# A mixture-of-experts loop on pairs of 64-row blocks in two column groups, plain fp32, with five weight slots

## The chip, the cores and the metric

The kernel runs on one core of a Trainium2 chip. The metric is device time in microseconds of one execution; lower is better. Times are the median of three runs.

## The reference

One layer of a diffusion backbone over 512 latent tokens of width 1024, with a 256-token context prefix. A mixer (an SSD branch, a Hyena branch, gates, projections) comes first, then a mixture of experts, each with its residual, and a final norm. Only the routed experts matter here:

```python
idx, w = route(xf, p['router_w'], p['router_bias'])    # 6 of 64 experts for each of 512 tokens
...
def expert_block(acc, blk):
    tok, wt, e = blk
    y = swiglu(xf[tok], e_gate[e], e_up[e], e_down[e])  # 1024 -> 256 (gate, up) -> 1024
    return acc.at[tok].add(y * wt[:, None]), None
```

The 3072 picks are sorted by expert and cut into blocks of rows of one expert. Everything is fp32. One expert has 2 MB of gate and up weights and 1 MB of down weights.

## The kernel before

The stages up to the router stand ahead of the expert loop, with waits between engines by semaphores. Then the shared expert is computed (L1594, L1611) while VectorE works out ranks and a slot for every pick. GpSimd writes 24 columns of picks into a table in DRAM (L1359), reads it back, and starts gathering rows.

The loop works on blocks of up to 128 rows of one expert, two halves of the block list in turn (u = 0, 1), each with its own weight buffers. For a block, by engine:

- GpSimd gathers the block's rows from `h2_rows` into `xg` (`gather_rows`, L1371, index copied by L1394) and adds the output rows into `token_outputs` with a scatter that accumulates (index L1400, scatter L1406). Rows of padding have an index out of bounds and are skipped.
- TensorE transposes the rows (`turn_rows`, L1131), forms gate and up for 256 hidden columns each as fp32r products of rounded parts and rests (`gate_up_half`, L1140 to L1142: three matmuls of 512 columns for each of eight k), transposes the hidden rows (`turn_hidden`, L1155) and multiplies by the down weights in plain fp32 (`down`, L1161: four matmuls; the trace has two records for each plain fp32 matmul).
- ScalarE rounds the weights (`round_weights`, L1147) and the transposed rows (L1166), applies SiLU (L1798) and copies half of the output out of PSUM (L1805).
- VectorE forms the rests (L1150, L1169), the hidden product (L2069), copies the hidden transposes (L2063) and the other half of the output (L2078).
- SyncE loads the weights of the next block's expert where it differs (`expert_dma`, L1247).

In TensorE's order a turn is: first half of gate and up of the next block, hidden transposes of this one, second half, row transposes of the block after, `down` of this one. GpSimd issues four gathers ahead of the loop; in the loop:

```python
pool.wait_ge(s_xt, i * 2 + u + 3)
...
gather_rows(u).then_inc(s_xg[u], 16)
...
pool.wait_ge(s_yea, i * 2 + u + 1)
pool.wait_ge(s_yeb, i * 2 + u + 1)
```

`s_xt` counts transposed row blocks, `s_yea` and `s_yeb` the two output copies. Each engine runs its instructions in the order written. After the loop SyncE reads the two token sums back (L1290, L1291), GpSimd adds them (L1416), and the residual and the final norm follow.

## Time and profile before

| | us |
|---|---|
| median of 3 runs | 1833.39 (1831.85 to 1833.98) |
| the profiled execution | 1827.1 |
| its span, first to last instruction | 1825.2 |
| TensorE busy | 1660.0 (91%) |
| VectorE, ScalarE, GpSimd busy | 935.1, 581.2, 475.7 |
| mean granted TensorE clock | 0.952 |
| moved by DMA | 291.12 MB, 160 GB/s over the span |

Busy time is the union of an engine's instructions over the span. A row of a group gives its line, engine, operation, shape and count, then busy time and the mean of one in ns, then the engine's idle time just before it and what ended it. Matmuls overlap in the trace, so the mean of one is longer than busy time divided by count. The granted clock is a share of 2.4 GHz.

### The profile page before, as it was taken

How to read it: one execution, taken by the hardware profiler on the slowest of the kernel's cores; microseconds unless marked ns; L12 is line 12 of the kernel's file. 1: busy time of each engine (PE TensorE's matmuls, PEld its weight loads, DVE VectorE, ACT ScalarE, POOL GpSimd, SP SyncE). 2: the span in 40 equal slices, each digit the busy share in tenths (PEclk: the TensorE clock that was granted, in tenths of full speed). 3: DMA queues.
4: the chain of work that ended last, by engine and by line, in shares of the span. 5: the costliest groups of instructions: out<-in, count | busy, mean ns of one | idle time of the engine just before them, and what ended most of it. 6: DMA issues, size and time to landing. Idle time of an engine off the chain costs nothing.

```text
span 1825.2 us, 19773 instructions
## 1 busy us (share of the span) xinstructions
PE 1660.0 (91%) x6391; PEld 1097.4 (60%) x6391; DVE 935.1 (51%) x1121; ACT 581.2 (32%) x708; POOL 475.7 (26%) x380
## 2 busy tenths in 40 slices
PE   5999898889999999999998987599999999999990
PEld 3555666544445888747543863466666766766670
DVE  1132256733123566535344353477767667676765
ACT  3333122222121211112000120255555555555552
POOL 0000155500011334200002104234343544334543
PEclk7999998889999999999999989799999999999995
DMA  7211011021121000016544303488999998879884
GB/s 309 74 47 46 24 27 66 1 74 72 69 75 52 12 7 12 1 64 248 215 161 146 156 35 122 167 289 285 335 330 332 327 333 285 270 264 330 292 280 147
DMA packets 53464, 291.12 MB, mean 160 GB/s; under 512 B 16714, under 2 KB 19762, under 8 KB 30888
## 3 DMA queue, kind: packets, MB, share of 16 engines
q1 hardware_dynamic: 31224, 257.98, 37.8%
q0 software_dynamic: 19296, 28.28, 6.5%
q10 hardware_dynamic: 2896, 4.20, 0.8%
q8 instruction: 32, 0.52, 0.1%
q14 instruction: 16, 0.13, 0.0%
HBM read 289.53 MB, written 39.96 MB: 181 GB/s over the span
## 4 chain that ended last, share of the span: by engine, by line
PE 41%; DMA 7%; DVE 6%; issue 3%; POOL 2%; ACT 2%; ACTq 0%; SPq 0%; DVEq 0%; POOLq 0%
PE ps L996 8%; PE ps L1161 7%; DMA arena<-in_w_gu 6%; PE ps L1140 5%; PE ps L1142 5%; PE ps L1141 5%; PE ps L1580 3%; PE ps L993 3%; PE ps L1131 2%; POOL slot_table L1359 1%; PE ps L1594 1%; DVE weight_parts_high L1150 1%; PE ps L877 1%; ACT weight_parts_high L1147 1%; PE ps L961 1%
## 5 line engine op out<-in xcount | busy, mean ns | idle before, releaser
L552 PE MATMUL ps<-arena 128*128 128x512 f32 (+1 forms) x736 | 291.0, 551 | 1.9 <-ACTq L515 1.9
L552 PEld LDWEIGHTS ps<-arena 128*128 128x128 f32 x736 | 138.5, 192 | 139.0 <-issue 133.2
L1161 PE MATMUL ps<-arena 128*128 128x512 f32 x480 | 215.9, 592 | 0.0
L1150 DVE TENSOR_TENSOR weight_parts_low<-arena,weight_parts_low 128x2048 fp32r<-128x2048 f32 x62 | 142.1, 2292 | 116.8 <-ACT weight_parts_low L1147 116.8
L1147 ACT CAST weight_parts_low<-arena 128x2048 fp32r<-128x2048 f32 x62 | 118.4, 1909 | 257.6 <-DMA arena<-in_w_gu 143.9
L1150 DVE TENSOR_TENSOR weight_parts_high<-arena,weight_parts_high 128x2048 fp32r<-128x2048 f32 x62 | 142.0, 2290 | 21.6 <-ACT weight_parts_high L1147 21.3
L996 PE MATMUL ps<-arena 128*128 128x512 f32 x352 | 152.7, 592 | 0.0
L624 DVE SCALAR_TENSOR_TENSOR arena<-ps,arena 128x511 f32<-128x511 f32 (+1 forms) x46 | 31.8, 691 | 216.2 <-ACT arena L596 216.2
L1406 POOL DMA_INDIRECT token_outputs<-arena x60 | 95.8, 1597 | 174.6 <-DVE arena L2078 166.8
L1161 PEld LDWEIGHTS ps<-arena 128*128 128x128 f32 x480 | 86.5, 190 | 86.1 <-issue 86.1
L877 PE MATMUL ps<-arena 128*128 128x256 f32 x512 | 119.9, 395 | 9.1 <-DVE arena L914 9.0
L1140 PE MATMUL ps<-weight_parts_low,rows_rounded 128*128 128x512 f32 x244 | 114.9, 471 | 5.8 <-DVE rows_rest L1169 4.1
L1147 ACT CAST weight_parts_high<-arena 128x2048 fp32r<-128x2048 f32 x62 | 118.0, 1903 | 0.0
L877 PEld LDWEIGHTS ps<-arena 128*128 128x128 f32 x512 | 100.9, 198 | 27.7 <-DVE arena L914 8.8
L996 PEld LDWEIGHTS ps<-arena 128*128 128x128 f32 x352 | 66.9, 190 | 79.9 <-issue 79.4
L1140 PE MATMUL ps<-weight_parts_high,rows_rounded 128*128 128x512 f32 x244 | 100.2, 411 | 0.0
L1142 PE MATMUL ps<-weight_parts_low,rows_rounded 128*128 128x512 f32 x244 | 96.7, 396 | 0.0
L1141 PE MATMUL ps<-weight_parts_low,rows_rest 128*128 128x512 f32 x244 | 96.3, 394 | 0.0
L1142 PE MATMUL ps<-weight_parts_high,rows_rounded 128*128 128x512 f32 x244 | 95.9, 393 | 0.0
L1141 PE MATMUL ps<-weight_parts_high,rows_rest 128*128 128x512 f32 x244 | 95.5, 391 | 0.0
L867 POOL TENSOR_TENSOR arena<-arena 128x1024 f32<-128x1024 f32 x8 | 18.8, 2349 | 277.0 <-DVE arena L862 277.0
L596 ACT ACTIVATE arena<-ps,arena 128x512 f32<-128x512 f32 (+1 forms) x46 | 33.5, 731 | 179.4 <-PE ps L552 177.1
(280 smaller groups left out, 2683.8 us busy)
## 6 DMA issues: line engine op xcount, KB each, us to landing
arena<-in_w_gu SPq DMA_DIRECT2D x53, 2048.0 KB, 11.3
arena<-in_w_down SPq DMA_DIRECT2D x52, 1024.0 KB, 7.0
arena<-in_w_in SPq DMA_DIRECT2D x30, 1024.0 KB, 4.8
arena<-in_ada SPq DMA_DIRECT2D x24, 1024.0 KB, 4.8
arena<-in_w_hy_out SPq DMA_DIRECT2D x4, 1024.0 KB, 4.7
arena<-in_w_ssm_out SPq DMA_DIRECT2D x4, 1024.0 KB, 4.8
arena<-in_w_o SPq DMA_DIRECT2D x4, 1024.0 KB, 4.8
arena<-token_outputs SPq DMA_DIRECT2D x8, 512.0 KB, 7.0
```

The lines of the kernel that those rows point to most:

```text
L552: mm = nc.tensor.matmul(bank(g % 4)[:, 0:n], ring[:, item % RING, k, c * P:(c + 1) * P], hT[:, k, t0:t0 + n], start=(k == 0), stop=(k == K ...
L877: mm = nc.tensor.matmul(bank(4 + 2 * ft + par)[:, cs * HQ:(cs + 1) * HQ], dft_f[:, cs, a, ft * P:(ft + 1) * P], src[:, a, :], start=(h == ...
L993: mm = nc.tensor.matmul(bank(4 + n % 4), t_parts[:, n % 2, a, k], h_parts[b][k // 2][:, k % 2], start=(k == 0 and a + b == 0), stop=(k == ...
L996: mm = nc.tensor.matmul(bank(4 + n % 4), ring[:, item % RING, k, c * P:(c + 1) * P], src[:, k, :], start=(k == 0), stop=(k == KD - 1))
L1140: nc.tensor.matmul(bank(u), x_round[:, u, kk, :], w[:, 0, k, :], start=(kk == 0), stop=False)
L1141: nc.tensor.matmul(bank(u), x_rest[:, u, kk, :], w[:, 0, k, :], start=False, stop=False)
L1142: mm = nc.tensor.matmul(bank(u), x_round[:, u, kk, :], w[:, 1, k, :], start=False, stop=(half == 1 and k == last))
L1147: return nc.scalar.copy(w_parts[half][:, 0], gu_w[:, u, half * (KD // 2):(half + 1) * (KD // 2), :])
L1150: return nc.vector.tensor_tensor(w_parts[half][:, 1], gu_w[:, u, half * (KD // 2):(half + 1) * (KD // 2), :], w_parts[half][:, 0].bitcast( ...
L1161: mm = nc.tensor.matmul(bank(5 + half), hhT[:, u, f, :], down_w[:, u, f, half * 512:(half + 1) * 512], start=(f == 0), stop=(f == 1))
L1406: nc.gpsimd.indirect_dma_start(out=y_dram[u], out_offset=bass.IndirectOffsetOnAxis(ap=idx_s[:, u], axis=0), in_=yo[:, u], in_offset=None, ...
L1580: mm = nc.tensor.matmul(bank(n % 4)[:, 0:W_CHUNK], mergedT[:, k, t * P:(t + 1) * P], ring[:, (AT_WO + j) % RING, k, :], start=(k == 0), st ...
```

## The change

The expert loop is written anew, and the tables that feed it:

- Blocks have up to 64 rows. Two consecutive blocks of the sorted list form a pair: 128 partitions in all, one gather and one scatter a pair. The output sums are one DRAM tensor of 1024 rows; the second block of a pair adds into its upper half.
- Gate and up, and down, are plain fp32 matmuls whose stationary operand has 64 columns (the block's rows): the first block of the pair fills output partitions 0 to 63, the second 64 to 127, two column groups of the array. Rounding and rests are gone.
- Each expert with rows (and experts 0 and 1 always) is loaded once, in order, into one of five slots of 3 MB each. TensorE reads the first block's weights from the slot at an offset from the table; for the second block ScalarE copies the gate and up weights (`copy_gu`) and VectorE the down weights (`copy_down`) to a fixed place.
- SyncE loads into a slot when the copies of the down weights (`s_bdn`) say it is free, and counts landed experts in `s_ready`.
- The table has four rows of 128 numbers: ready count and slot offset of each block, expert number, and the count at which a slot is free. VectorE works them out with small operations ahead of the shared expert's product; TensorE transposes four columns instead of one.
- GpSimd issues two gathers ahead of the loop, and a scatter also waits for the scatter before it. The wait for the stores of the shared output moves from the loop to ahead of it.
- The loads of the shared expert's weights move to an earlier place of SyncE's list; experts 0 and 1 are loaded ahead of the router's result.

```diff
@@ -36,10 +36,13 @@
 EG, TOPG = 8, 4
 SCALE_R = 2.5
 PAIR_STRIDE = 8
-PAD_PAIR = L * PAIR_STRIDE
-MAX_BLOCKS = E + (L * TOPK - E) // P
+PAD_PAIR = 2 * L * PAIR_STRIDE
+HB = P // 2
+MAX_BLOCKS = E + (L * TOPK - E) // HB
 NPAIR_IT = (MAX_BLOCKS + 1) // 2
-NBLK = 2 * NPAIR_IT + 2
+NBLK = NPAIR_IT + 2
+SLOTS, SLOT_LEN = 5, 3 * 2 * D
+PRELOADED = 2
 TWO_PI = 6.283185307179586
 TP_HI = 6.28125
...
@@ -1132,23 +1147,18 @@
                                          xg[:, u, k * P:(k + 1) * P], ident)
             mm.then_inc(s_xt, 1)
 
-        def gate_up_half(pe, u, half):
-
...
-        def round_weights(u, half):
-            return nc.scalar.copy(w_parts[half][:, 0], gu_w[:, u, half * (KD // 2):(half + 1) * (KD // 2), :])
-
-        def rest_weights(u, half):
-            return nc.vector.tensor_tensor(w_parts[half][:, 1], gu_w[:, u, half * (KD // 2):(half + 1) * (KD // 2), :],
-                                           w_parts[half][:, 0].bitcast(F32), ALU.subtract)
+        def gate_up(pe, u, p, off):
+
+            for k in range(KD):
+                if k % 4 == 0:
+                    pe.wait_ge(s_bgu, p * 2 + (k // 4 + 1))
+                nc.tensor.matmul(bank(u)[0:HB, :], xgT[:, u, k, 0:HB],
...
+                    mm.then_inc(s_half, 1)
 
         def turn_hidden(pe, u):
             for f in range(2):
@@ -1156,18 +1166,40 @@
                                          hh[:, u, f * P:(f + 1) * P], ident)
             mm.then_inc(s_th, 1)
 
-        def down(pe, u, half):
+        def down(pe, u, half, off):
+                at = ring_at + KD * 2 * DE + f * D + half * 512
+                nc.tensor.matmul(bank(5 + half)[0:HB, :], hhT[:, u, f, 0:HB], arena[:, bass.ds(off + at, 512)],
+                                 start=(f == 0), stop=(f == 1))
+                mm = nc.tensor.matmul(bank(5 + half)[HB:P, :], hhT[:, u, f, HB:P], down_b[:, f, cs],
                                       start=(f == 0), stop=(f == 1))
             mm.then_inc(s_ym, 1)
 
-        def round_rows(u):
-            return nc.scalar.copy(x_round[:, u], ps[:, 3:5, :].rearrange("p b (k n) -> p (b k) n", k=4))
-
-        def rest_rows(u):
-            return nc.vector.tensor_tensor(x_rest[:, u], ps[:, 3:5, :].rearrange("p b (k n) -> p (b k) n", k=4),
-                                           x_round[:, u].bitcast(F32), ALU.subtract)
+        def second_of(eng, p):
+
+            off = eng.value_load(table[0:1, bass.ds(p * 2 + (P + 1), 1)], min_val=0, max_val=(SLOTS - 1) * SLOT_LEN)
+            ready = eng.value_load(table[0:1, bass.ds(p * 2 + 1, 1)], min_val=1, max_val=E)
+            return off, ready
+
+        def copy_gu(off, half):
+            n = KD * DE
+            return nc.scalar.copy(gu_b.rearrange("p k n -> p (k n)")[:, half * n:(half + 1) * n],
+                                  arena[:, bass.ds(off + (ring_at + half * n), n)])
+
+        def copy_down(off):
+            return V.tensor_copy(down_b.rearrange("p f n -> p (f n)"),
+                                 arena[:, bass.ds(off + (ring_at + KD * 2 * DE), 2 * D)])
+
+        def copy_rows(u):
+            return nc.scalar.copy(xgT[:, u], ps[:, 3:5, :].rearrange("p b (k n) -> p (b k) n", k=4))
...
@@ -1230,65 +1262,72 @@
...
+            def load_expert(slot, e):
+                at = ring_at + slot * SLOT_LEN
+                sp.dma_start(arena[:, at:at + KD * 2 * DE],
+                             d["w_gu"][bass.ds(e, 1)].rearrange("a p k n -> p (a k n)")).then_inc(s_exp_l[slot], 16)
+                sp.dma_start(arena[:, at + KD * 2 * DE:at + SLOT_LEN],
+                             d["w_down"][bass.ds(e, 1)].rearrange("a p k n -> p (a k n)")).then_inc(s_exp_l[slot], 16)
+
             for t in range(LT_):
+                if t == LT_ - 1:
...
+            sp.wait_ge(s_dst, LT_)
+            sp.wait_ge(s_shy, 2 * LT_)
+            sp.sem_inc(s_pseen, 1)
...
+            for a in range(PRELOADED, SLOTS):
+                load_expert(a, nc.sync.value_load(table[0:1, 2 * P + a:2 * P + a + 1], min_val=0, max_val=E - 1))
+            for a in range(SLOTS):
+                sp.wait_ge(s_exp_l[a], 32)
+                sp.sem_inc(s_ready, 1)
+
+            def load_when_free(slot, a):
+
+                free = nc.sync.value_load(table[0:1, bass.ds(a + (3 * P - SLOTS), 1)], min_val=1,
+                                          max_val=NPAIR_IT + 3)
+                e = expert_at(a)
+                sp.wait_ge(s_bdn, free)
                 sp.sem_inc(s_pseen, 1)
+                load_expert(slot, e)
+
...
+            sp.wait_ge(s_bdn, free)
+            sp.sem_inc(s_pseen, 1)
+            load_expert(0, e)
+            with sp.Fori(1, 1 + (E - 1) // SLOTS) as i:
+                for u in range(SLOTS):
+
+                    with sp.If(i * SLOTS + (u + 1) < active_n):
+                        load_when_free((u + 1) % SLOTS, i * SLOTS + (u + 1))
+                    with sp.If(i * SLOTS + u < active_n):
+                        sp.wait_ge(s_exp_l[u], i * 32 + 32)
+                        sp.sem_inc(s_ready, 1)
+
...
@@ -1373,42 +1412,39 @@
+            for u in range(2):
+                nc.gpsimd.tensor_copy(idx_g[:, u], tokens[:, u:u + 1]).then_inc(s_pi, 1)
+                pool.wait_ge(s_pi, u + 1)
+                gather_rows(u).then_inc(s_xg[u], 16)
+            pool.wait_ge(s_yst, 16 * LT_)
...
+            with pool.Fori(0, NPAIR_IT // 2) as i:
                 for u in range(2):
...
-                        pool.wait_ge(s_xt, i * 2 + u + 3)
...
+                    with pool.If(i * 2 + u < pairs_n):
+
+                        pool.wait_ge(s_xt, i * 2 + u + 1)
+                        pool.wait_ge(s_xg[u], i * 16 + 16)
...
                         gather_rows(u).then_inc(s_xg[u], 16)
 
                         pool.wait_ge(s_sca[u], i * 16)
...
+                        pool.wait_ge(s_sca[1 - u], i * 16 + 16 * u)
                         pool.wait_ge(s_yea, i * 2 + u + 1)
                         pool.wait_ge(s_yeb, i * 2 + u + 1)
-                        pool.wait_ge(s_yst, 16 * LT_)
...
                         nc.gpsimd.indirect_dma_start(
-                            out=y_dram[u], out_offset=bass.IndirectOffsetOnAxis(ap=idx_s[:, u], axis=0),
-                            in_=yo[:, u], in_offset=None, bounds_check=L - 1,
+                            out=y_dram, out_offset=bass.IndirectOffsetOnAxis(ap=idx_s[:, u], axis=0),
+                            in_=yo[:, u], in_offset=None, bounds_check=2 * L - 1,
                             oob_is_err=False, compute_op=ALU.add).then_inc(s_sca[u], 16)
...
@@ -1604,48 +1640,54 @@
...
+            pe.wait_ge(s_xg[0], 16)
+            turn_rows(pe, 0)
+            pe.wait_ge(s_xea, 1)
...
+            gate_up(pe, 0, 0, nc.tensor.value_load(table[0:1, P:P + 1], min_val=0, max_val=(SLOTS - 1) * SLOT_LEN))
+            pe.wait_ge(s_xg[1], 16)
+            turn_rows(pe, 1)
+            with pe.Fori(0, NPAIR_IT // 2) as i:
+                for u in range(2):
+                    q = i * 2 + u
+                    with pe.If(q < pairs_n):
+                        with pe.If(q + 1 < pairs_n):
+                            off = slot_of(q + 1)
+                            ready = nc.tensor.value_load(table[0:1, bass.ds(q * 2 + 2, 1)], min_val=1, max_val=E)
+                            pe.wait_ge(s_xea, q + 2)
+                            pe.wait_ge(s_ready, ready)
+                            gate_up(pe, 1 - u, q + 1, off)
+                        pe.wait_ge(s_h, q + 1)
                         turn_hidden(pe, u)
+                        pe.wait_ge(s_xea, q + 2)
                         pe.wait_ge(s_xg[u], i * 16 + 32)
                         turn_rows(pe, u)
+                        off = slot_of(q)
+                        pe.wait_ge(s_hte, q + 1)
+                        pe.wait_ge(s_bdn, q + 2)
+                        pe.wait_ge(s_yea, q)
+                        down(pe, u, 0, off)
+                        pe.wait_ge(s_yeb, q)
+                        down(pe, u, 1, off)
...
@@ -1769,38 +1811,42 @@
...
+            def copy_second_gu(p):
+                off, ready = second_of(nc.scalar, p)
+                act.wait_ge(s_ready, ready)
+                for half in range(2):
+                    act.wait_ge(s_half, p * 2 + (half - 1))
+                    copy_gu(off, half).then_inc(s_bgu, 1)
+
...
+                    q = i * 2 + u
+                    with act.If(q < pairs_n):
+                        with act.If(q + 2 < pairs_n):
+                            copy_second_gu(q + 2)
+                        act.wait_ge(s_xt, q + 3)
+                        copy_rows(u).then_inc(s_xea, 1)
+                        with act.If(q + 1 < pairs_n):
+                            act.wait_ge(s_half, q * 2 + 4)
+                            silu_gate(1 - u).then_inc(s_sg, 1)
+                        act.wait_ge(s_ym, q * 2 + 1)
                         act.wait_ge(s_sca[u], i * 16)
                         nc.scalar.copy(yo[:, u, 0:512], bank(5)).then_inc(s_yea, 1)
...
@@ -1998,84 +2044,104 @@
...
+                        dve.wait_ge(s_ym, q * 2 + 2)
                         dve.wait_ge(s_sca[u], i * 16)
                         V.tensor_copy(yo[:, u, 512:1024], bank(6)).then_inc(s_yeb, 1)
+                        with dve.If(q + 1 < pairs_n):
+                            off, ready = second_of(nc.vector, q + 1)
+                            dve.wait_ge(s_ready, ready)
+                            dve.wait_ge(s_bgu, q * 2 + 4)
+                            copy_down(off).then_inc(s_bdn, 1)
+                            dve.wait_ge(s_sg, q + 2)
+                            hidden(1 - u, q + 1).then_inc(s_h, 1)
...
```

## Rows read from the trace of the kernel before

**Rows 1.** The page's first part: busy us, share of span, instructions.
```profile
PE 1660.0 (91%) x6391; PEld 1097.4 (60%) x6391; DVE 935.1 (51%) x1121; ACT 581.2 (32%) x708; POOL 475.7 (26%) x380
```

**Rows 2.** Windows: length, busy per engine (count), granted clock, DMA share, GB/s.
```profile
6.00:36.00 30.00, 16.29 (x134) 7.01 (x135) 3.58 (x7) 10.68 (x21) 0.00 (x0) 0.66 1.02 419
1171.85:1783.00 611.15, 606.59 (x2520) 420.08 (x2520) 430.06 (x361) 334.22 (x301) 262.04 (x239) 1.00 0.86 298
```

**Rows 3.** Timeline of one block late in the loop: start, length, engine, line.
```profile
1751.36 0.80 PE L1140 MATMUL ps<-weight_parts_low,rows_rounded 128*128 128x512 f32 x1
...
1753.58 0.68 DVE L2078 COPY arena<-ps 128x512 f32<-128x512 f32 x1
...
1755.14 1.60 POOL L1406 DMA_INDIRECT token_outputs<-arena  x1 [1.43 <-DVE arena L2078]
...
1757.51 1.04 PE L1131 MATMUL ps<-arena 128*128 128x128 f32 x8
...
1758.38 3.60 PE L1161 MATMUL ps<-arena 128*128 128x512 f32 x8
...
1760.31 1.05 POOL L1371 DMA_INDIRECT arena<-h_rows,arena  x1 [0.86 <-POOL arena L1394]
...
1761.42 0.80 PE L1140 MATMUL ps<-weight_parts_low,rows_rounded 128*128 128x512 f32 x1
```

**Rows 4.** Source lines L1371 (gather), L1406 (scatter), L1394: ns, issue to landing us.
```profile
DMA to landing us min/median/max: 2.2/6.6/11.6
...
L1406 POOL DMA_INDIRECT token_outputs<-arena x60: 1592/1596/1624, 1185.4 to 1785.8; - x60
...
DMA to landing us min/median/max: 4.2/10.3/13.7
...
L1394 POOL COPY arena<-arena x60: 180/612/2300, 1179.1 to 1779.3; 128x1 int32 x60
```

**Rows 5.** Source line L1247 (weight loads), and the timeline around the first load.
```profile
L1247 SPq DMA_DIRECT2D arena<-in_w_gu x53: 332/333/352, 1126.3 to 1754.0; - x53
...
DMA to landing us min/median/max: 4.7/8.9/14.5
...
1123.85 0.28 DVE L2033 CAST arena<-ps 1x128 int32<-1x128 f32 x1 [4.86 <-PE ps L1607]
...
1126.34 0.88 SPq L1247 DMA_DIRECT2D arena<-in_w_gu  x2
```

**Rows 6.** Groups of matmuls by shape.
```profile
L1161 PE MATMUL ps<-arena 128*128 128x512 f32 x480 | 215.9, 592 | 0.0
...
L1446 PE MATMUL ps<-arena 128*32 128x512 f32 x16 | 1.9, 598 | 0.0
```

**Rows 7.** Groups of ScalarE and VectorE in the loop, and L1829.
```profile
L1147 ACT CAST weight_parts_low<-arena 128x2048 fp32r<-128x2048 f32 x62 | 118.4, 1909 | 257.6 <-DMA arena<-in_w_gu 143.9 <-PE ps L1142 74.5 <-DVE arena L2040 39.2
...
L1150 DVE TENSOR_TENSOR weight_parts_high<-arena,weight_parts_high 128x2048 fp32r<-128x2048 f32 x62 | 142.0, 2290 | 21.6 <-ACT weight_parts_high L1147 21.3
...
L1166 ACT CAST rows_rounded<-ps 128x1024 fp32r<-128x1024 f32 x62 | 62.8, 1013 | 46.7 <-PE ps L1131 46.0
...
L1805 ACT COPY arena<-ps 128x512 f32<-128x512 f32 x60 | 35.1, 585 | 0.0
...
L1798 ACT ACTIVATE arena<-ps 128x256 f32<-128x256 f32 x60 | 23.0, 383 | 36.6 <-PE ps L1142 36.6
...
L1829 DVE TENSOR_SCALAR arena<-arena x6: 748/749/752, 32.8 to 36.1; 128x1024 f32<-128x1024 f32 x6
```

**Rows 8.** Timeline and window of TensorE at the shared expert's output.
```profile
1118.47 5.23 PE L1611 MATMUL ps<-arena 128*128 128x512 f32 x8 [4.89 <-DVE arena L2026]
...
1118.00:1122.00 4.00, 3.53 (x5) 0.57 0.02 1
```

**Rows 9.** Timeline at the start and at the end of the loop.
```profile
1157.18 1.94 PE L1131 MATMUL ps<-arena 128*128 128x128 f32 x8 [21.84 <-DMA arena<-h_rows,arena]
...
1784.21 0.68 DVE L2078 COPY arena<-ps 128x512 f32<-128x512 f32 x1
```

More of the change, by code:

```diff
@@ L468, in build @@
         s_xz = sem("rows_cleared")
-        s_gul = [sem(f"gate_up_loaded_{u}") for u in range(2)]
-        s_dnl = [sem(f"down_loaded_{u}") for u in range(2)]
+        s_exp_l = [sem(f"expert_loaded_{u}") for u in range(SLOTS)]
+        s_ready = sem("experts_ready")
+        s_bgu = sem("second_gate_up_copied")
+        s_bdn = sem("second_down_copied")
         s_xg = [sem(f"rows_gathered_{u}") for u in range(2)]
@@ L1249, in expert_of @@
-            def expert_of(j):
-                return nc.sync.value_load(erow[0:1, bass.ds(j, 1)], min_val=0, max_val=E - 1)
-            def load_if_new(e, before, dst, name, done):
-                sp.sem_inc(s_pseen, 1)
-                with sp.If(before < e):
-                    expert_dma(dst, name, e, done)
-                with sp.Else():
-                    sp.sem_inc(done, 16)
-            first = [expert_of(steps_n * u) for u in range(2)]
-            for u in range(2):
-                expert_dma(gu_w[:, u], "w_gu", first[u], s_gul[u])
@@ L1616, in _ @@
             pe.wait_ge(s_brow, 2)
[L1617 to L1635 removed]
+            pairs_n = nc.tensor.value_load(nstep[0:1, 0:1], min_val=1, max_val=NPAIR_IT)
@@ new lines, in _ @@
+            act.wait_ge(s_yst, 16 * LT_)
+            for half in range(2):
+                copy_gu(off, half).then_inc(s_bgu, 1)
+            act.wait_ge(s_xt, 1)
+            copy_rows(0).then_inc(s_xea, 1)
+            copy_second_gu(1)
+            act.wait_ge(s_xt, 2)
+            copy_rows(1).then_inc(s_xea, 1)
+            act.wait_ge(s_half, 2)
+            silu_gate(0).then_inc(s_sg, 1)
+            with act.Fori(0, NPAIR_IT // 2) as i:
+                for u in range(2):
+                    q = i * 2 + u
[8 more added lines that the diff above has]
+                        act.wait_ge(s_ym, q * 2 + 1)
@@ new lines, in _ @@
+            off, ready = second_of(nc.vector, 0)
+            dve.wait_ge(s_ready, ready)
+            dve.wait_ge(s_bgu, 2)
+            copy_down(off).then_inc(s_bdn, 2)
+            dve.wait_ge(s_sg, 1)
+            hidden(0, 0, True).then_inc(s_h, 1)
+            pairs_n = nc.vector.value_load(nstep[0:1, 0:1], min_val=1, max_val=NPAIR_IT)
+            with dve.Fori(0, NPAIR_IT // 2) as i:
+                for u in range(2):
+                    q = i * 2 + u
+                    with dve.If(q < pairs_n):
+                        dve.wait_ge(s_th, q + 1)
```

340 lines of the change are left out of this document (144 added, 196 removed).

## The prediction

> **What bounds the kernel now.** I read the page first, then busy time by stretch, then the expert loop line by line and in order of time. The page says TensorE is busy 91% of the span [rows 1]. The windows split that up: from 1171.85 to 1783.00 us, which is the expert loop, TensorE is busy 606.6 of 611.2 us at full clock, ScalarE 334, VectorE 430, DMA share 0.86 at 298 GB/s [rows 2]. The reader is to see that nothing but TensorE is at its limit, though DMA isn't far off: a pure load stream reaches 419 GB/s at a share of 1.02 in the kernel's first stage [rows 2].
>
> The timeline of one block shows the period: L1140 starts at 1751.36 and again at 1761.42, so 10.06 us a block [rows 3]; 60 blocks (60 scatters, [rows 4]) make 604 us. In it 24 fp32r matmuls and the two transposes of the hidden rows take 6.15 us, the eight transposes of rows 0.87 (1757.51 to 1758.38), the four plain fp32 matmuls of `down`, eight records, about 3.4. GpSimd shows the hidden part: the scatter of a block starts 0.88 us after VectorE's output copy ends (1754.26 to 1755.14), takes 1.6, and the gather that follows is for the block two turns later. No TensorE row in the loop waits for it.
>
> **What the change does to TensorE's work.** The reference's router, counted over these inputs, uses 52 experts; in 128-row blocks that makes 60 blocks, as the trace shows, in 64-row blocks 81, so 41 pairs. Expert 0 is loaded though it has no rows: 53 loads of 3.15 MB. Before there are 53 too [rows 5]: "streamed once" saves no bytes.
>
> A plain fp32 matmul of 512 columns is two records of 0.43 us (eight in 3.60 us, the last one's tail of about 0.2 taken off, [rows 3]; the mean of all is 215.9/480 = 0.45, [rows 6]). Whether two column groups run at once is shown by L1446, the same kind of matmul in four groups: 16 records of 512 columns in 1.9 us where one behind the other makes 16 x 0.43 = 6.9 [rows 6]. So I take full overlap: `gate_up` 8 x 0.86 = 6.9 us a pair, `down` 4 x 0.86 = 3.4, transposes 0.87 and 0.15, together 11.3. 41 pairs make 463 us against 604: TensorE alone would gain 140. The bounds are 11.3 and, if the groups ran in turn, 21.6.
>
> The Trainium skill, "TensorE: Matmul & The Clock Gate", Part 3, speaks against full overlap: three column tiles gave 2.38 times, not 3. By that share of 0.79 a `down` would take 4.3 us instead of 3.4, and the sum would be some 36 us higher; the row of L1446 decides for me (3.6 times with four groups).
>
> Rounding and rest parts go away (L1147 and L1150, two of each a block): they lay beside TensorE and give nothing. In their place ScalarE copies the second expert's gate and up weights (2 x 1.9 us at L1147's price, [rows 7]), VectorE its down weights. A copy of 128x2048 is bounded by two L1829 (1.5 us) and one L1150 (2.3); I take 2.2, L1150 being of the same width.
>
> **The new turnaround, which I think decides.** Before, four gathers run ahead and the one issued in a turn is used two turns later. Now only two are issued ahead, and TensorE in turn q waits (`s_xg[u], i*16+32`) for the gather that GpSimd issues in its own turn q. That stands in GpSimd's order behind the scatter of pair q-1, which waits for both output copies, so for the end of `down` q-1. And TensorE's turn q has `turn_rows` ahead of `down`. So each `down` waits for a gather that waits for the last `down`. The circle, from the end of one `down`: output copy 0.68; to the scatter 0.88; scatter 1.60; index copy 0.61; gap to the gather 0.86 [rows 3, 4]. That is 4.6 us. Then the gather's landing, 2.2 least, 6.6 median, 11.6 most [rows 4]; then 0.87 and 3.4: 15.5 at the median, bounds 11.1 and 20.5. The gather shares a queue with the scatter issued 3 us ahead of it, whose median landing is 10.3: if it lands 0.9 us after that one, the circle is 1.6 + 10.3 + 0.9 + 4.3 = 17.1. I take 16. `gate_up` (6.9) lies inside the wait. It is 4.7 us above TensorE's 11.3, and what is late next is everything: copies, scatter and slots all hang on `down`. The engines now read slots from the table into registers: SyncE's first load is issued 2.2 us after the table's copy ended (1124.13 to 1126.34, [rows 5]) with three such reads between, so 0.7 at most each; TensorE's one ahead of `down` lies beside the transposes' 0.87, and would cost 40 x 0.7 = 28 us without them. The new wait of a scatter for the one before (10.3, at most 13.7, [rows 4]) is covered by the 16.
>
> **The slots.** SyncE announces expert a (`s_ready`) only after it has issued the load of a+1, and that waits for the slot of a-4 (`s_bdn`, set by VectorE's copy after the last `down` of that expert). ScalarE in turn q starts with the copy of pair q+2's second expert, and the output copy of pair q is queued behind it. Walking the 41 pairs: in 8 turns (3, 4, 7 to 10, 25, 26) the wanted expert's own load waits for pair q's slot; in 8 more (5, 6, 15, 23, 24, 27, 33, 34) only its announcement. A held turn goes: output copy, down-weight copy 2.2, SyncE's two issues 0.7 (0.33 each, [rows 5]), ScalarE's 2 x 1.9 + 1.0 + 0.4 + 0.6 = 5.8 [rows 7], then the scatter. That adds 8.7 us. Where the load itself is late, its landing comes on top: 4.7 to 14.5 for one issue [rows 5], 7.5 for 3.15 MB at 419 GB/s and some start; I take 10. So 8 x 8.7 + 8 x 18.7 = 219 us, bounds 0 (if loads are always ahead) and 255. In such turns the load queue is emptier and few rows are gathered: 2 us less each, -32.
>
> **The clock.** Before L1611 at 1118.47 us TensorE waits 4.89 us, and 1118 to 1122 then runs at a granted 0.57 [rows 8], most of it at 1.2 GHz, the lower level. 4 us at 0.57 lose 1.7. Each ordinary turn now has such a gap of about 4.7 us just ahead of the transposes and `down`, which are on the circle: 1.7 each for 24 turns, twice that for the 16 held ones, whose gaps are longer: 95 us. Bounds 0 and 40 x 4.3 = 172.
>
> **Ahead and behind.** The tables cost VectorE some 25 small operations more, 5 us, ahead of the shared expert's output. The start of the loop is set by the slot table and the first gather (first transposes at 1157.18, after 21.84 us of waiting, [rows 9]), so that is hidden; without this cover it would be 5 us. The slot writes begin up to 3 us earlier, which I leave out. From 1157.2: transposes 1.9, copy 1.0, `gate_up` 0 partly at the low clock 9.5, rows of pair 1 and their copy 3, `gate_up` 1 6.9, transposes and `down` 4.5: first `down` ends at 1184. Behind the last `down` come copy, scatter, loads, sums, norm: the span's 1825.2 - 1784.2 = 41 us as now [rows 9].
>
> **The sum.** 1184 + 40 x 16 + 219 - 32 + 95 + 41 = 2147 us of span; the execution stands 1.9 above its span and the median of the runs 6.3 above that execution: 2155 us.
>
> **Rivals.**
> - The slots never hold: TensorE is 4 to 5 us per pair slower than planned, so loads get ahead. For it: 16 of the 41 pairs lie within one expert. Against it: six experts in three pairs don't fit in five slots. 1184 + 640 + 41 x 1.7 + 41, and 8 on top: 1943, between 1870 and 2030.
> - Faster: gathers land before TensorE is through `gate_up`, and the circle closes in its shadow. Its place is the wait for `s_xg` in TensorE's turn; it decides from a landing under 6.9 - 4.6 = 2.3 us. Against it: the least of 64 is 2.2. Then DMA binds: 48 loads of 3.15 MB and 25 MB of rows at 298/0.86 = 346 GB/s are 509 us: 1184 + 509 + 41 + 8 = 1742.
> - The column groups don't overlap (in this, the change doesn't do what it says): gate_up 13.8 hides the gather, a turn is 13.8 + 0.15 + 0.87 + 6.9 = 21.7 us; 1184 + 868 + 219 + 54 - 32 + 41 + 8 = 2342. L1446 speaks against it.
>
> **Chances.** Both turnarounds as forecast 0.63, own range 1990 to 2310 (landings of 5 to 7.7 us, clock and slots at two thirds of their bounds); slots never hold 0.17; faster 0.13; groups in turn 0.07. The range 1885 to 2325 leaves out the last two. About 0.2% is what a measurement can tell from no change here: faster 0.12, within it 0.01, slower 0.87.
>
> **What would show it.** `turn_rows` waiting for the gather some 4 to 5 us in nearly every turn; a period of 15 to 19 us in pairs 11 to 22 and 28 to 32, and 25 to 38 in pairs 4 to 10; loop clock well under 1.0, with TensorE busy under 70% of it; DMA share near 0.5; `gate_up` at 0.43 us for two records of different groups. A loop without waits for rows makes it wrong at its root; a loop with that wait alone makes it too high by some 200.

## The result: 19% slower, 2180 us against 1833

The kernel with the change takes 2179.98 us (median of 4 runs, 2179.45 to 2181.88), the kernel before 1832.62 us beside it (4 runs, 1829.74 to 1833.98). The ratio is 1.190, its 95% interval 1.1879 to 1.192. The forecast was 2155 us. The profiled execution took 2179.45 us, 1.9 above its span of 2177.6; the forecast of that span was 2147.

**The profile after.** The first part of the page, to be read against [rows 1]: busy us, share of the span, instructions.
```profile
PE 1629.0 (75%) x6228; PEld 883.2 (41%) x6229; DVE 613.6 (28%) x955; ACT 467.2 (21%) x609; POOL 334.4 (15%) x300
```
No engine is at its limit any more. The windows (columns as in [rows 2]) are the loop from the first scatter to the last, a turn with new loads, one without, and one that was held:
```profile
1198.40:2137.60 939.20, 554.41 (x2280) 201.81 (x2276) 110.87 (x160) 214.21 (x195) 123.03 (x161) 0.79 0.51 183
...
1617.69:1639.28 21.59, 13.37 (x60) 5.25 (x58) 2.74 (x4) 5.68 (x5) 3.07 (x4) 0.84 0.86 329
1952.00:1965.75 13.75, 11.90 (x60) 4.38 (x58) 2.73 (x4) 5.68 (x5) 3.07 (x4) 1.00 0.32 67
1393.81:1425.92 32.11, 13.62 (x60) 4.72 (x58) 2.83 (x4) 5.37 (x5) 3.06 (x4) 0.71 0.56 212
```
TensorE's work in the loop went from 606.6 us to 554.4, and the loop from 611 us to 939: it is busy 59% of it, at a granted clock of 0.79 instead of 1.00, and DMA's share fell from 0.86 to 0.51. The work of a turn hardly differs between the three turns (11.9 to 13.6 us of TensorE); what differs is the waiting.

The groups in the loop, to be read against [rows 6] and [rows 7] (busy us, mean ns of one, idle time ahead and what ended it):
```profile
L1155 PE MATMUL ps<-arena 128*64 x628 | 315.0, 660 | 224.9 <-ACT arena L1195 224.9
L1158 PE MATMUL ps<-arena 128*64 128x512 f32 x628 | 314.9, 660 | 0.0
...
L1187 ACT COPY arena<-arena 128x2048 f32 x78 | 146.5, 1897 | 529.6 <-SPq L1322 413.5 <-PE ps L1158 116.1
...
L1146 PE MATMUL ps<-arena 128*128 128x128 f32 x328 | 61.8, 350 | 154.3 <-DMA arena<-h_rows,arena 154.3
...
L1191 DVE COPY arena<-arena 128x2048 f32 x40 | 49.1, 1227 | 43.2 <-issue 43.2
```
L1155 and L1158 are the two column groups of `gate_up`, L1187 and L1191 the weight copies of ScalarE and VectorE, L1146 `turn_rows`, L1322 SyncE's announcement. Of TensorE's 385 idle us in the loop, 225 end when ScalarE, behind its weight copy, has copied the rows (L1195), and 154 when gathered rows land. Before, TensorE waited for no rows in the loop, and under 6 us in all for VectorE's rests.

**A held turn**, in order of time (start, length, engine, line; L1441 is the scatter, L1410 the gather, L1851 and L2137 the two output copies, L1270 and L1272 the loads):
```profile
1387.48 3.70 ACT L1187 COPY arena<-arena 128x2048 f32 x2 [28.18 <-SPq L1322]
...
1392.26 0.59 ACT L1851 COPY arena<-ps 128x512 f32<-128x512 f32 x1
...
1393.81 1.61 POOL L1441 DMA_INDIRECT token_outputs<-arena  x1 [29.62 <-ACT arena L1851]
...
1396.49 1.06 POOL L1410 DMA_INDIRECT arena<-h_rows,arena  x1 [0.88 <-POOL arena L1429]
...
1401.28 1.09 PE L1146 MATMUL ps<-arena 128*128 128x128 f32 x8
...
1407.87 1.23 DVE L1191 COPY arena<-arena 128x2048 f32 x1 [1.08 <-issue]
1409.34 0.33 SPq L1270 DMA_DIRECT2D arena<-in_w_gu  x1
...
1419.59 3.70 ACT L1187 COPY arena<-arena 128x2048 f32 x2 [26.75 <-SPq L1322]
```
ScalarE stands still for 28.18 us until a load is announced. The output copy of a pair long done is queued behind its weight copy, the scatter behind that, the gather behind the scatter. VectorE's copy at 1407.87 then frees the slot, SyncE loads 0.2 us after its end, and ScalarE waits again.

**Two ordinary turns**, first the one with new loads, then the one without:
```profile
1617.69 1.61 POOL L1441 DMA_INDIRECT token_outputs<-arena  x1 [17.19 <-DVE arena L2137]
...
1620.36 1.05 POOL L1410 DMA_INDIRECT arena<-h_rows,arena  x1 [0.85 <-POOL arena L1429]
...
1631.31 1.97 PE L1146 MATMUL ps<-arena 128*128 128x128 f32 x8 [8.22 <-DMA arena<-h_rows,arena]
```
```profile
1952.00 1.61 POOL L1441 DMA_INDIRECT token_outputs<-arena  x1 [19.42 <-DVE arena L2137]
...
1954.67 1.05 POOL L1410 DMA_INDIRECT arena<-h_rows,arena  x1 [0.85 <-POOL arena L1429]
...
1959.25 1.09 PE L1146 MATMUL ps<-arena 128*128 128x128 f32 x8 [1.85 <-DMA arena<-h_rows,arena]
```
From the issue of the gather to the transposes it is 10.95 us in the first and 4.58 in the second. In the first a load of 3 MB had been issued at 1619.23 and another at 1622.79, and the transposes themselves run at the lower clock (1.97 us instead of 1.09). Among the turns with new loads beside the gather nearly all have 9.4 to 11.4 us between the two, among the others most have 3.7 to 6.2.

### The profile page after: what moved, and what is told of

Its sections match the earlier page's. It is cut to its first block, busy times and chain, and to the rows that moved or that the text cites. A ratio compares the mean times of both kernels' runs of the same rounds, so it can differ in the third digit from the quotient of the medians.

```text
span 2177.6 us, 19916 instructions
## 1 busy us (share of the span) xinstructions
PE 1629.0 (75%) x6228; PEld 883.2 (41%) x6229; DVE 613.6 (28%) x955; ACT 467.2 (21%) x609; POOL 334.4 (15%) x300
## 4 chain that ended last, share of the span: by engine, by line
PE 31%; DMA 17%; issue 7%; DVE 5%; POOL 3%; ACT 2%; ACTq 1%; DVEq 1%; POOLq 1%; SPq 1%
DMA arena<-h_rows,arena 12%; PE ps L1173 8%; PE ps L1011 6%; PE ps L1155 5%; DMA arena<-in_w_down 4%; PE ps L1146 3%; PE ps L1616 3%; PE ps L1008 2%; POOL slot_table L1398 1%; PE ps L1630 1%; DVE arena L1191 1%; DVE arena L2137 1%; ACT arena L1195 1%; PE ps L892 1%; DMA arena<-in_w_in 1%
## 5 line engine op out<-in xcount | busy, mean ns | idle before, releaser
L1155 PE MATMUL ps<-arena 128*64 x656 | 329.9, 661 | 229.7 <-ACT arena L1195 227.1
L1158 PE MATMUL ps<-arena 128*64 128x512 f32 x656 | 329.8, 661 | 0.0
L1155 PEld LDWEIGHTS ps<-arena 128*64 128x64 f32 x656 | 97.8, 152 | 453.2 <-issue 452.9
L1187 ACT COPY arena<-arena 128x2048 f32 x82 | 154.0, 1897 | 590.9 <-SPq L1322 413.5
L567 PEld LDWEIGHTS ps<-arena 128*128 128x128 f32 x736 | 140.8, 195 | 142.5 <-issue 136.7
L1146 PE MATMUL ps<-arena 128*128 128x128 f32 x344 | 64.9, 350 | 174.9 <-DMA arena<-h_rows,arena 174.8
L1441 POOL DMA_INDIRECT token_outputs<-arena x41 | 66.3, 1617 | 807.8 <-ACT arena L1851 400.1
L1173 PE MATMUL ps<-arena 128*64 x328 | 179.0, 696 | 0.0
L1175 PE MATMUL ps<-arena 128*64 128x512 f32 x328 | 179.0, 696 | 0.0
L1011 PE MATMUL ps<-arena 128*128 128x512 f32 x352 | 152.7, 592 | 0.0
L2137 DVE COPY arena<-ps 128x512 f32<-128x512 f32 x41 | 28.4, 692 | 377.7 <-PE ps L1175 377.7
L1146 PEld LDWEIGHTS ps<-arena 128*128 128x128 f32 x344 | 52.2, 181 | 183.9 <-DMA arena<-h_rows,arena 182.8
L892 PEld LDWEIGHTS ps<-arena 128*128 128x128 f32 x512 | 100.9, 198 | 27.7 <-DVE arena L929 8.8
L1011 PEld LDWEIGHTS ps<-arena 128*128 128x128 f32 x352 | 66.9, 190 | 79.9 <-issue 79.4
L1158 PEld LDWEIGHTS ps<-arena 128*64 128x64 f32 x656 | 97.8, 152 | 0.0
L1173 PEld LDWEIGHTS ps<-arena 128*64 128x64 f32 x328 | 48.8, 161 | 102.7 <-issue 102.7
L1195 ACT COPY arena<-ps 128x1024 f32<-128x1024 f32 x43 | 43.4, 1008 | 173.3 <-PE ps L1146 173.3
```

The costliest lines, as they stand in the source:

```text
L567: mm = nc.tensor.matmul(bank(g % 4)[:, 0:n], ring[:, item % RING, k, c * P:(c + 1) * P], hT[:, k, t0:t0 + n], start=(k == 0), stop=(k == K ...
L892: mm = nc.tensor.matmul(bank(4 + 2 * ft + par)[:, cs * HQ:(cs + 1) * HQ], dft_f[:, cs, a, ft * P:(ft + 1) * P], src[:, a, :], start=(h == ...
L1011: mm = nc.tensor.matmul(bank(4 + n % 4), ring[:, item % RING, k, c * P:(c + 1) * P], src[:, k, :], start=(k == 0), stop=(k == KD - 1))
L1146: mm = nc.tensor.transpose(bank(3 + k // 4)[:, (k % 4) * P:(k % 4 + 1) * P], xg[:, u, k * P:(k + 1) * P], ident)
L1155: nc.tensor.matmul(bank(u)[0:HB, :], xgT[:, u, k, 0:HB], arena[:, bass.ds(off + (ring_at + k * 2 * DE), 2 * DE)], start=(k == 0), stop=(k ...
L1158: mm = nc.tensor.matmul(bank(u)[HB:P, :], xgT[:, u, k, HB:P], gu_b[:, k, :], start=(k == 0), stop=(k == KD - 1))
```

## The experiments

Each is the kernel with the change plus the edit shown; where one builds on another, this is said. "Turn" is the time from one scatter to the next. "Ordinary", "announcement" and "load-held" turns are the 24, 8 and 8 of the prediction's list; in the kernel with the change they take 19.8, 25.1 and 32.7 us on average. Where ScalarE's weight copy stands behind its other work or is gone (runs 4, 5, 7 and 9 to 12), the wait for a load shows one turn later, and the turns are counted so. Runs 1 to 9 are one execution each, runs 10 to 12 four; the kernel before took 1833 to 1837 us beside them.

**1. Gathers ahead.** Two more gathers are issued ahead of the loop, so that the one issued in a turn is used two turns later, as in the kernel before. `NBLK` grows by 2 and the counts of the waits by 16 or 2.
```diff
+            for u in range(2):
+                pool.wait_ge(s_xt, u + 1)
+                pool.wait_ge(s_xg[u], 16)
+                nc.gpsimd.tensor_copy(idx_g[:, u], tokens[:, 2 + u:3 + u]).then_inc(s_pi, 1)
+                pool.wait_ge(s_pi, u + 3)
+                gather_rows(u).then_inc(s_xg[u], 16)
```


> The changed kernel with four gathers issued ahead of the loop instead of two, so that the gather of GpSimd's turn q is for pair q+4 and is used two turns later. Theory (a gather turnaround in every turn, plus a slot turnaround in 16 turns): TensorE no longer waits for rows (175 us of waiting in the changed kernel), the 24 ordinary turns fall from 19.8 to about 12 to 14 us, the 16 held turns by some 5 us: 1960 to 2060 us. Rival (the slots alone bind, the wait for rows only fills time that the weights take anyway): 2150 to 2180.

Measured: 1972.55 us, 207 less, with a loop of 733.5. The wait of L1146 for rows is gone from the list of waits, ordinary turns take 12.5 us on average, announcement turns 21.7, load-held ones 32.6. So the gather issued in its own turn cost 7.3 us in each of 24 turns (175 us), 3.4 in each of the 8 announcement turns and nothing in the load-held ones, where ScalarE is later anyway.

**2. Loads left out.** The loads of the 48 experts that come behind the first five, and their waits, are left out; TensorE and the copies read what lies in the slots. The output is another.
```diff
...
-                    with sp.If(i * SLOTS + (u + 1) < active_n):
-                        load_when_free((u + 1) % SLOTS, i * SLOTS + (u + 1))
                     with sp.If(i * SLOTS + u < active_n):
-                        sp.wait_ge(s_exp_l[u], i * 32 + 32)
                         sp.sem_inc(s_ready, 1)
```


> The changed kernel without the loads of 48 of the 53 experts (left out: the weights of all experts after the fifth; later pairs compute with the weights that lie in the slots); readiness is counted at once. Theory: no turn is held, and with no loads in the queues every gather lands as in the turns without a load (about 4.5 us after issue), so every turn takes the 14 us that six ordinary turns take now: 40 x 14 = 560 instead of 939, about 1800 us. Rival (the landing of a gather does not depend on the loads): 19.8 us in every turn, about 2035.

Measured: 1793.69 us. Nearly every turn takes 14 us, ordinary or not: this is the circle through the gather when no load is in its way.

**3. Both together**, edits 1 and 2.

> Both edits together: four gathers ahead, and the weights of all experts after the fifth left out. Theory: TensorE's own work is what is left, 11.3 to 12 us a turn, 470 us for the loop, 1690 to 1730 us. Rival (column groups overlap less in a dense stretch, or register reads and copies bind): over 1760.

Measured: 1707.65 us, and every turn takes 11.7 us. The loop's window (as in [rows 2]):
```profile
1197.00:1664.00 467.00, 463.42 (x2288) 176.09 (x2284) 109.41 (x160) 215.57 (x195) 122.33 (x160) 0.99 0.27 50
```
TensorE is busy 463 of 467 us at full clock. So the plan that the change is built on, 11.3 us of TensorE a pair, nearly holds (463.4 / 40 = 11.6); the two kinds of wait make the other 472 us of the 939. The gather alone makes 86 of them (553.65 - 467.3, runs 2 and 3), the loads alone 266 (733.5 - 467.3, runs 1 and 3), and 120 come only when both are there. Nearly all of those lie in the 24 ordinary turns (19.8 us, against 12.5, 14.1 and 11.7 in runs 1, 2 and 3), where the loads slow the gather down.

**4. Output copy ahead of the weight copy**, alone: ScalarE copies the weights for pair q+2 behind the output of pair q.
```diff
-                        with act.If(q + 2 < pairs_n):
-                            copy_second_gu(q + 2)
                         act.wait_ge(s_xt, q + 3)
...
                         nc.scalar.copy(yo[:, u, 0:512], bank(5)).then_inc(s_yea, 1)
+                        with act.If(q + 2 < pairs_n):
+                            copy_second_gu(q + 2)
```


> The changed kernel with ScalarE's copy of the second expert's weights for pair q+2 moved from the start of its turn q to the end, behind the copy of pair q's output. Theory: in the 16 held turns the scatter and the next gather no longer stand behind the wait for the slot and run beside it, so these turns lose 6 to 10 us each; ordinary turns stay: 2020 to 2090 us. Rival (the load's landing alone sets the held turns, whatever is queued behind): within 15 us of 2180.

Measured: 2108.53 us, 71 less and a little above what was expected. Of 16 held turns 8 stay, at 31 to 34 us, one turn later than before; the others become ordinary ones.

**5. Edits 1 and 4 together.**

> Four gathers ahead, and ScalarE's copy of the gate and up weights for pair q+2 stands behind the output copy of pair q, correct result. If the two waits (rows gathered late, output copy queued behind the weight copy) are separate terms, their savings add: 1972.6 less the 71 that the second saved alone gives 1902; 1880 to 1925. If with the rows ahead it is the loads themselves that set the held turns, moving the copy gives little: 1945 to 1975.

Measured: 1991.65 us, outside both expectations: 19 more than edit 1 alone, 14 of them in the loop. The savings don't add. Ordinary turns are now 13.9 us instead of 12.5, since the weight copy starts only after `down`, when TensorE already wants the copied weights (at 1216.59 it waits 2.03 us for L1187), and the load-held turns are still 30.6, where edit 1 alone has 32.6.

**6. Announcement ahead of the next load**, alone: SyncE announces expert a as soon as it has landed and then turns to a+1.
```diff
-                    with sp.If(i * SLOTS + (u + 1) < active_n):
-                        load_when_free((u + 1) % SLOTS, i * SLOTS + (u + 1))
                     with sp.If(i * SLOTS + u < active_n):
                         sp.wait_ge(s_exp_l[u], i * 32 + 32)
                         sp.sem_inc(s_ready, 1)
+                    with sp.If(i * SLOTS + (u + 1) < active_n):
+                        load_when_free((u + 1) % SLOTS, i * SLOTS + (u + 1))
```


> SyncE announces expert a as soon as it has landed and only then turns to the load of a+1. If eight turns wait only for the announcement, they fall from 25.1 to the ordinary 20 us, and the total by some 40, to 2140. Rival: the order before lets two loads queue up, and with one load at a time each pays its start of some 2 us and the load-held turns, which need two new experts, grow by 5 to 10 us: 2180 to 2240.

Measured: 2076.06 us, 104 less, more than either theory allowed. Announcement turns fall from 25.1 to 19.4 us (46 in all), load-held ones stay (32.8), and ordinary ones fall from 19.8 to 17.3 (60 in all). The last part was not foreseen. The turns that pay for a slow gather are fewer: 7 of the 24 ordinary turns were under 17.5 us, now 16 are. The trace shows what differs in them. In the kernel with the change the load goes out 1.1 us ahead of the gather in nearly every such turn, as both follow the last `down`. Now SyncE often turns to a load only when the one before it has landed, in the middle of a turn:
```profile
1851.29 1.05 POOL L1410 DMA_INDIRECT arena<-h_rows,arena  x1 [0.85 <-POOL arena L1429]
...
1854.27 0.34 SPq L1270 DMA_DIRECT2D arena<-in_w_gu  x1
...
1856.10 1.09 PE L1146 MATMUL ps<-arena 128*128 128x128 f32 x8 [2.08 <-DMA arena<-h_rows,arena]
```
The load ahead of this gather was issued 8.9 us before it, the next one 3.0 us behind it, and the rows are there after 4.8 us. In ten turns with such a spacing it is 4.3 to 6.6 us to the transposes; in the eleven in which a load is issued at most 1.3 us ahead of the gather it is 9.1 to 11.4.

**7. Edits 1, 4 and 6 together.**

> Gathers ahead, weight copy behind the output copy, announcement ahead of the next load, together. If the announcement order is a term of its own: 1902 less 8 turns x 5 to 9 us = 1830 to 1865. If one load at a time costs as much as the announcement gives: 1895 to 1940.

Measured: 1996.38 us, 5 more than run 5; both expectations missed. With the gathers ahead TensorE waits for no slow gather, and an early announcement is worth nothing in the sum: load-held turns stay at 30 to 31 us, and of the announcement turns some fall from 20.6 to 14 us and two rise to 30.

**8. One column group.** On run 3: the second block's matmuls write to the same 64 columns as the first's, so the output is the two blocks' sum; `down` has the same edit.
```diff
-                mm = nc.tensor.matmul(bank(u)[HB:P, :], xgT[:, u, k, HB:P], gu_b[:, k, :],
-                                      start=(k == 0), stop=(k == KD - 1))
+                mm = nc.tensor.matmul(bank(u)[0:HB, :], xgT[:, u, k, HB:P], gu_b[:, k, :],
+                                      start=False, stop=(k == KD - 1))
...
```


> Gathers ahead and the loads of 48 experts left out, and on top the second block of each pair is multiplied into the same column group as the first, summed with it (so the output is another). If the two column groups overlap fully, this adds 8 x 0.86 + 4 x 0.86 = 10.3 us of TensorE to each of 41 turns of 11.7: a turn is about 22 us and the total 1708 + 41 x 10.2 = 2125, 2090 to 2150. If they overlapped only in the records and not in fact, the total stays at 1708 to 1750.

Measured: 2126.03 us, each turn 21.99 us instead of 11.69. The 10.3 us between them are 12 matmuls at 0.86 (10.32): the two groups overlap wholly.

**9. Slot free at the down product.** On run 5: the slot table holds the count of down products (`s_ym`) after which a slot is free, instead of the count of VectorE's weight copies (`s_bdn`).
```diff
-            V.tensor_tensor(ecol[:, 3:4], small_f[:, 0:1], small_f[:, 1:2], ALU.subtract).then_inc(s_be, 1)
+            link(V.tensor_tensor(small_f[:, 0:1], small_f[:, 0:1], small_f[:, 1:2], ALU.subtract))
+            V.tensor_scalar(ecol[:, 3:4], small_f[:, 0:1], 2.0, 1.0, ALU.mult, ALU.max).then_inc(s_be, 1)
...
-                sp.wait_ge(s_bdn, free)
+                sp.wait_ge(s_ym, free)
```


> Gathers ahead and weight copy behind the output copy, as in the run of 1991.7 us, and now a slot is free when the pair that used it last has finished its down product, not when VectorE has copied the down weights of the pair after. Theory: in the 15 held turns of 30.5 us each load stands in a circle of load, ScalarE's copy, VectorE's copy, release, next load, one turn long. Released at the down product the circle is two turns long, and what is left is 6.3 MB of new weights a turn at 346 to 419 GB/s, 15 to 18 us: held turns of 18 to 21, total 1991.7 less 15 x 10 = 1840, 1800 to 1880. Rival: the held turns are the transfer itself with its start, whichever event frees the slot: 1970 to 1995.

Measured: 1959.27 us, 32 less, and both theories missed: the announcement turns, 20.6 us in run 5, take 17 to 21, but the load-held ones, 30.6 there, still take 27 to 31 (29.0 on average). A circle through VectorE's copy existed, but behind it stands another one.

**10. VectorE copies the whole output.** On runs 1 and 9 without edit 4: ScalarE's turn is rows, silu, weight copy for pair q+2; both output halves are VectorE's.
```diff
-                        act.wait_ge(s_ym, q * 2 + 1)
-                        act.wait_ge(s_sca[u], i * 16)
-                        nc.scalar.copy(yo[:, u, 0:512], bank(5)).then_inc(s_yea, 1)
+                        with act.If(q + 2 < pairs_n):
+                            copy_second_gu(q + 2)
...
+                        V.tensor_copy(yo[:, u, 0:512], bank(5)).then_inc(s_yea, 1)
+                        dve.wait_ge(s_ym, q * 2 + 2)
```


> Gathers ahead, release at the down product, and both halves of the output copied by VectorE, so that ScalarE's turn is rows, silu, then the weight copy for pair q+2, which nothing of pair q stands behind. Against the run before of this call the ordinary turns lose the 1.5 us that the copy behind the output copy cost (13.9 to about 12.3): 24 x 1.5 = 36 less, 1770 to 1835. If VectorE's 0.6 us more a turn sits on the path, 1 us a turn comes back: up to 1850.

Measured: 1909.98 us (4 runs), ratio to the kernel before 1.0415 (1.0394 to 1.0436): 49 less than run 9, where 36 were foreseen, but far above the number expected, since that counted on run 9's turns of 18 us. It is the fastest version that computes the whole result, and slower than the kernel before. Its timeline shows the second circle (L2140 and L2142 are the output copies):
```profile
1354.89 0.69 DVE L2142 COPY arena<-ps 128x512 f32<-128x512 f32 x1 [0.93 <-PE ps L1175]
1355.10 0.33 SPq L1270 DMA_DIRECT2D arena<-in_w_gu  x1
...
1358.08 0.34 SPq L1270 DMA_DIRECT2D arena<-in_w_gu  x1
...
1368.97 3.70 ACT L1187 COPY arena<-arena 128x2048 f32 x2 [16.38 <-SPq L1322]
...
1371.02 1.11 PE L1155 MATMUL ps<-arena 128*64 x1 [16.17 <-ACT arena L1187]
...
1385.01 0.69 DVE L2142 COPY arena<-ps 128x512 f32<-128x512 f32 x1 [0.93 <-PE ps L1175]
```
`down` of a pair frees the slot, two experts are loaded at once and the first is usable after 13.9 us, its copy's half takes 1.9, and TensorE, which has `gate_up` of that pair ahead of the next `down`, does 13.4 us of work from there; with the 0.8 until the next load goes out it is 30.1 us, one behind the other.

**11. Run 10 with edit 6.**

> As the run before of this call, and SyncE announces an expert before it turns to the next load. If some turns still wait for an announcement alone, 0 to 40 us less than that run. If two loads in flight are worth more than an early announcement, 10 to 60 us more, since in turns that need two new experts each load then pays its start alone.

Measured: 1973.93 us, ratio 1.0764 (1.0747 to 1.0782): 64 more than run 10, just past the dearer theory's 60. Once gathers are ahead, two loads in flight are worth more than an early announcement.

**12. A sixth slot.** On run 10: both weight copies, and the waits for them, are left out and their memory becomes a sixth slot. The second block of each pair is multiplied by a fixed piece of memory instead of its expert's weights, so its output is another. TensorE waits until the second block's expert has landed.
```diff
-SLOTS, SLOT_LEN = 5, 3 * 2 * D
+SLOTS, SLOT_LEN = 6, 3 * 2 * D
...
-                mm = nc.tensor.matmul(bank(u)[HB:P, :], xgT[:, u, k, HB:P], gu_b[:, k, :],
+                mm = nc.tensor.matmul(bank(u)[HB:P, :], xgT[:, u, k, HB:P], rows[:, 3, 0:2 * DE],
...
-                mm = nc.tensor.matmul(bank(5 + half)[HB:P, :], hhT[:, u, f, HB:P], down_b[:, f, cs],
+                mm = nc.tensor.matmul(bank(5 + half)[HB:P, :], hhT[:, u, f, HB:P], rows[:, 3, cs],
```


> As the fastest version so far (gathers ahead, release at the down product, output copied by VectorE, 1910 us), with both weight copies left out and their memory made a sixth slot. The second block of each pair is multiplied by a fixed piece of memory instead of its expert's weights, so its output is another, while every load, release and TensorE instruction stays. Theory: with five slots and a copy the load for pair q+2 starts when pair q is done and the product that TensorE does next needs it, so turns with two new experts cost landing, copy and product one behind the other, 27 to 31 us. With six slots a turn of slack comes in and 6.3 MB at 346 to 419 GB/s remain, 15 to 18 us: loop 24 x 12 + 16 x 17.5 = 568 against 672, total 1806, 1780 to 1850, faster than the kernel before. Rival: the held turns come from the landing itself, 14 us for two experts at once, and one slot more only shifts them by a turn: 1870 to 1910.

Measured: 1756.20 us (4 runs), ratio 0.957 (0.9547 to 0.9592). The window of its loop:
```profile
1198.00:1715.00 517.00, 471.97 (x2278) 176.50 (x2274) 87.51 (x159) 51.65 (x79) 121.95 (x161) 0.97 0.89 330
```
Load-held turns take 17.5 us, as expected. The announcement turns, which the expectation put at 17.5 too, take 12.9, and the ordinary ones 11.4 instead of 12; that is why the total lies 50 us under the 1806. DMA's share is 0.89, near the 0.86 of the kernel before. So copies and the missing slot together cost 154 us in run 10. The run takes the copies and the missing slot away at once and doesn't say how much is whose.

## Why the prediction was right, and which of its terms were off

The root was right: the likeliest case came, at 2180 against 2155 and within its own range. Its terms against the trace:

- **TensorE's work, 11.3 us a pair with full overlap: right, 11.6 measured (run 3).** A pair of records, one for each column group, starts every 0.43 us:
```profile
1395.67 0.59 PE L1155 MATMUL ps<-arena 128*64 x1
1395.68 0.59 PE L1158 MATMUL ps<-arena 128*64 128x512 f32 x1
1396.10 0.59 PE L1155 MATMUL ps<-arena 128*64 x1
```
  Run 3's turn is 11.7 us, run 8's 22.0. By the share of 0.79 taken from the Trainium skill, "TensorE: Matmul & The Clock Gate", Part 3, `down` would have been 0.9 us longer; here two groups give all of 2 times.
- **Start: too early by 12.5 us.** The first output copy starts at 1196.69, `down` ends about 1196.5, the forecast said 1184. The rows of the slot table land at 1155.33 (8.04 us of VectorE's wait) where they landed at 1148.33 before, and the first transposes start at 1167.11 instead of 1157.18 [rows 9]. Of these 9.9 us, 2.4 are a table that is read back later (1148.41 against 1146.05): its writes start 2.1 us later, where the prediction had them earlier. Beside the loads issued from 1148.29 on, the table then lands after 6.9 us instead of 2.3, and the first rows come 10.3 us after the issue of their gather instead of 5.6. So the gather term was too small here as well, at a place where I took the trace of before as it was.
- **Ordinary turns: 17.7 forecast, 19.8 measured: the term that was mis-sized most, +50 us.** The step that failed is the gather's landing inside "I take 16". The trace of before gives a median of 6.6, and I used one number; here landings go two ways:
```profile
DMA to landing us min/median/max: 3.2/7.8/12.4
```
  Without a load beside it a gather lands in 4.6 us and the turn is 14 us, with one in 11 and the turn is 21 to 23.7. Neither kind lies in the 15 to 19 us that the prediction named as its sign. The alternative worked out there, a gather landing 0.9 us behind its scatter, is not what sets the late landings: those come mostly 4 to 5 us behind their scatter. Of the early landings some do come within 1 us of it.
- **Held turns: the right sixteen, each too long.** Exactly the 16 turns named have a scatter that waited for ScalarE's output copy:
```profile
POOL token_outputs L1441 <- ACT arena L1851: 400.1, 16, 29.6
```
  Announcement turns were put at 26.1 us and take 25.1; load-held ones at 36.1 and take 32.7 (-8 and -27 us in all). VectorE's weight copy takes 1.23 us, not 2.2, and lies even under the lower bound of 1.5: L1150, a subtraction of two operands, was the wrong neighbour. The transposes of load-held turns hardly wait for rows, since no load goes out beside their gather.
- **The clock: 95 us forecast, 91 measured** as what TensorE's busy time grows by in the loop (554.4, against 463.4 in run 3 for as many instructions), at a granted 0.79 against 0.99. Split otherwise than I had it: a held turn costs as much as an ordinary one (13.62 and 13.37 us of TensorE against 11.90), not twice. The slow stretch lies on the circle in both kinds: in the held turn at the start of `gate_up`, in the ordinary one in the transposes and `down`, 6.3 us where the turn without loads has 4.8.
- **`turn_rows` waits in nearly every turn: half right.** It waits in 30 turns, 161 us of loop, up to 9.3 us and not 4 to 5 in each.
- **Tail: 41 forecast, 41.8 measured** (from L2137 at 2135.77 to the end of the span).

12.5 + 50 - 8 - 27 + 1 is 28.5, rounding aside the 30.6 between 2147 and 2177.6. The errors of the slots (-35) and of the landings and the start (+62) partly cancelled, so that the sum came as near as 25 us is in part luck.

Of the rivals, "the slots never hold" didn't come: 16 turns were held. Run 2 is nearest to it, 1794 against its 1943, but has no loads at all, so its gathers are undisturbed. "The groups run in turn" is ruled out by run 8. "Faster" is what run 12 reaches, 1756 against the 1742 worked out for it, with a DMA share of 0.89: its price was nearly right, but its condition needs gathers ahead, an earlier release of slots, one slot more and no weight copies, and such a kernel computes another output.

What stays open: no run moves a load against a gather with all else equal, so that the time of issue is what shortens run 6's ordinary turns is read from its trace and not shown by an edit; how much of run 12's gain is the copies' and how much the slot's; and how a version with six slots could be had while the second block's weights need a copy. That wasn't tried.

## What to carry to other kernels

Halving the matmul time of a loop makes everything else in it the bound: before such a change, follow from the end of one iteration's last product each chain back to the next one's (gather, slot release, load, copy), and count how many iterations it spans. One that closes within a single iteration adds its latency to each; here two more gathers in flight gave back 207 us, and one slot more with the copies gone another 154. Two repairs that each gain alone can gain nothing together, when both shorten waits in front of the same transfer and the second costs something in the other turns (edit 4 saves 71 us alone and costs 19 on top of edit 1).

## What the runs showed of the hardware

- A small indirect gather takes 2.4 times as long beside large loads: 4.58 us from issue to the transposes without one, 10.95 us with 3 MB loads issued 1.1 us ahead and 2.4 behind. In run 6 the gathers with a load issued at most 1.3 us ahead are the late ones, 9.1 to 11.4 us; with the last load 8.9 us ahead and the next 3.0 us behind it is 4.8 us. The Trainium skill, "DMA: Bandwidth & Descriptors", section "Queues, rings and completion order", says that each DMA engine serves its queues in turn, a packet at a time. That would fit, as GpSimd's gathers and SyncE's loads go through different queues here (q0 and q1 on the page of the profile); the lines shown give the durations, not the order of the packets. A median over gathers of both kinds describes neither.
- Plain fp32 matmuls in two column groups of 64 overlap wholly: 11.69 us a turn against 21.99 with both in one group (run 8), the 12 x 0.86 us of one group's matmuls.
- VectorE copies 128x2048 fp32 in 1.23 us, ScalarE in 1.90; before, L1147's cast of that size took 1.91 [rows 7].
- Two experts loaded at once (6.3 MB) make the first usable only 13.9 us after its issue (run 10). In run 6, which loads one at a time, the median w_gu lands after 7.8 us and the median w_down after 9.9; in run 10 after 11.5 and 14.6.
